# Swapping the order of the U and V gathers in the steps of a PEER expert layer

## The edit

In every step of the main loop of a layer, for each k, the U gather of the next unit is issued ahead of the V gather of the present unit. The waits, the slots and the other engines' programs stay as they are. The opening of a layer, in which unit 0 is gathered, isn't touched.

```diff
                 for lu in range(1, UNITS):
                     for k in range(TOPK):
-                        get_v(lu, k)
                         if lu + 1 < UNITS:
                             get_u(lu + 1, k)
+                        get_v(lu, k)
```

## The computation

```python
def chunk(hc):
    ...
    eidx = e1 * N_KEYS + e2
    gate = jax.nn.softmax(sc, axis=-1)
    z = jax.nn.gelu(jnp.einsum('cd,chkd->chk', hc, u_tab[eidx]), approximate=False)
    coef = (gate * z.astype(jnp.float32)).astype(hc.dtype)
    return jnp.einsum('chk,chkd->cd', coef, v_tab[eidx])
```

## The kernel as it stood

| | |
|---|---|
| time, median of 3 runs | 2634.44 us (2632.85 to 2634.78) |
| time of the profiled execution | 2637.65 us |
| its span | 2635.6 us |
| busy: TensorE, VectorE, GpSimd, ScalarE | 1690.9, 1401.7, 1097.6, 307.3 us |
| gathers (software queue) | 1,152 gathers, 604.05 MB, 59.5% of 16 engines' span |
| one gather on GpSimd | 939 ns |
| gather, issue to landing, median | 6.9 us |
| one z on VectorE | 1220 ns |

### Profiler output for the unedited kernel

The page is one execution under the profiler, slowest core; times in us unless marked ns, Lnnn a source line. Parts: engine busy times, 40 slices in busy tenths (PEclk is TensorE's granted clock), DMA queues, the critical chain, the costliest instruction groups (busy, mean ns, idle before and its releaser), DMA issues.

```text
span 2635.6 us, 23280 instructions
## 1 busy us (share of the span) xinstructions
PE 1690.9 (64%) x8416; PEld 877.0 (33%) x8416; DVE 1401.7 (53%) x3441; ACT 307.3 (12%) x589; POOL 1097.6 (42%) x1215
## 2 busy tenths in 40 slices
PE   6998754545354544699589897788545454444546
PEld 3776500000000010276389896466001010000102
DVE  1042766666666664322862634725766666666643
ACT  2211100000100000113221211012000001000000
POOL 2001566766666665300000000004666666666663
PEclk7999876667766676899789997699667666676668
DMA  8653899999999999724100002426999999999996
GB/s 358 282 205 123 337 357 371 381 372 374 383 359 385 366 387 384 264 109 159 57 1 1 1 1 106 160 79 241 366 390 357 387 366 386 362 389 365 384 365 249
DMA packets 177377, 722.65 MB, mean 274 GB/s; under 512 B 19824, under 2 KB 20336, under 8 KB 170480
## 3 DMA queue, kind: packets, MB, share of 16 engines
q0 software_dynamic: 165888, 604.05, 59.5%
q1 hardware_dynamic: 9216, 108.88, 10.5%
q10 hardware_dynamic: 2160, 8.24, 0.8%
HBM read 715.09 MB, written 6.01 MB: 274 GB/s over the span
## 4 chain that ended last, share of the span: by engine, by line
PE 36%; POOL 21%; DMA 18%; DVE 13%; issue 10%; ACT 1%; DVEq 0%; SPq 0%; POOLq 0%; ACTq 0%
POOL ARENA L1775 21%; PE ps L554 15%; DMA ARENA<-in_peer_u,CURU 14%; PE ps L675 6%; PE ps L790 5%; DVE ARENA L1380 3%; DMA ARENA<-in_peer_v,CURV 3%; DMA W<-in_w_ada 1%; PE ps L513 1%; PE ps L523 1%; DVE ST L1372 1%; PE ps L539 1%; PE ps L645 1%; DVE ARENA L1516 1%; PE ps L884 1%
## 5 line engine op out<-in xcount | busy, mean ns | idle before, releaser
L675 PE MATMUL ps<-ARENA,ST 128*32 128x512 f32 x2304 | 749.0, 881 | 563.7 <-DMA ARENA<-in_peer_v,CURV 364.7
L1775 POOL DMA_INDIRECT ARENA<-in_peer_u,CURU x576 | 540.7, 939 | 1141.3 <-DVE GX L1331 924.8
L1380 DVE SCALAR_TENSOR_TENSOR ARENA<-ARENA,ps 128x1024 f32<-128x1024 f32 x576 | 700.7, 1220 | 544.9 <-DMA ARENA<-in_peer_u,CURU 539.4
L1775 POOL DMA_INDIRECT ARENA<-in_peer_v,CURV x576 | 541.1, 939 | 364.0 <-PE ps L675 205.4
L675 PEld LDWEIGHTS ps<-ARENA,ST 128*32 128x32 f32 x2304 | 127.0, 140 | 1139.5 <-DMA ARENA<-in_peer_v,CURV 742.2
L554 PE MATMUL ps<-H,W 128*128 128x288 f32 x1024 | 261.0, 418 | 2.8 <-DVEq L1704 2.8
L554 PEld LDWEIGHTS ps<-H,W 128*128 128x128 f32 x1024 | 199.9, 196 | 58.9 <-DVEq L1704 3.0
L1023 ACT ACTIVATE GX<-GX 128x16 f32<-128x16 f32 x36 | 7.8, 216 | 1237.2 <-DVE GX L1331 1236.9
L790 PE MATMUL ps<-W 128*128 128x128 f32 (+1 forms) x1088 | 132.2, 285 | 20.6 <-DVEq L1176 20.4
L790 PEld LDWEIGHTS ps<-W 128*128 128x128 f32 (+1 forms) x1088 | 128.7, 199 | 24.1 <-DVEq L1176 23.1
L554 PE MATMUL ps<-ARENA,W 128*128 128x288 f32 x512 | 127.5, 413 | 0.0
(11 more groups left out here) (268 smaller groups left out, 1731.7 us busy)
## 6 DMA issues: line engine op xcount, KB each, us to landing
W<-in_w_ada SPq DMA_DIRECT2D x24, 2048.0 KB, 11.0
W<-in_peer_wq SPq DMA_DIRECT2D x8, 2048.0 KB, 8.1
W<-in_conv_w_in SPq DMA_DIRECT2D x6, 2048.0 KB, 14.1
ARENA<-in_peer_u,CURU POOLq DMA_INDIRECT x576, 6.9
ARENA<-in_peer_v,CURV POOLq DMA_INDIRECT x576, 6.9
W<-in_conv_w_out SPq DMA_DIRECT2D x2, 2048.0 KB, 9.9
W<-in_rwkv_wr SPq DMA_DIRECT2D x2, 2048.0 KB, 13.3
W<-in_rwkv_wk SPq DMA_DIRECT2D x2, 2048.0 KB, 9.5
```

The costliest lines, as they stand in the source:

```text
L675: m = pe.matmul(ps[QUAD * j:QUAD * (j + 1), ACC_BANK + i, :], ST[:, k, :], RVV[:, v_slot(k), i * 512:(i + 1) * 512], start=(lu % 8 == 0 an ...
L1380: v.scalar_tensor_tensor(RU[:, k % RING, :], RU[:, k % RING, :], 1.0, HROW, ALU.mult, ALU.mult, accum_out=ZB[:, u % 2, k:k + 1]).then_inc( ...
L1775: pool.indirect_dma_start(ring[:, slot, :], None, tab, bass.IndirectOffsetOnAxis(ap=idx, axis=0)).then_inc(landed[slot], 16)
```

## Measured

The kernel now needs 3.3% less time.

| | before | after |
|---|---|---|
| median of the runs compared | 2634.57 us (2632.85 to 2634.78) | 2548.63 us (2542.83 to 2551.64) |
| ratio | | 0.9673, 95% interval 0.9654 to 0.9691 |
| span of the profiled execution | 2635.6 us | 2547.9 us |
| one step of the main loop, median of 30 | 44.70 us | 42.03 us |
| issues from the U gather of k = 4 (counted) up to the V gather of k = 8 (not counted) | 7 | 9 |

The kernel is 86 us faster. The last four lines are worked out from the starts and waits of the gathers in the timelines; a step is the distance from one V gather of k = 8 to the next. 32 steps that are 2.67 us shorter make 85 us, so nearly the whole change of the time lies there.

The account below looks back on a forecast made before the run. The prediction took the loop to set the step, then the DMA engines to limit it at 43.5 us; gaining 1.1 to 1.6 us over 16 steps in two layers gives 35 to 51 us. Taking 35, it forecast 2600 us, range 2576 to 2632.

Parts of the forecast that it names:

- The step is set by this loop and not by issue or transfer: Main loop: the chain's 14.1 us plus 31.0 us for the other 25 issues make 45.1 us, the step before the change.
- The loop would then take 42.6 us: Main-loop step after the change: nine issues inside the 14.1 us chain, 23 outside taking 28.5 us, together 42.6 us.
- The chain of 14.1 us in the sum: From the U gather issued at 756.70 over landing, VectorE and matmuls to the V gather at 770.80: 14.1 us.
- The DMA engines don't allow less than 43.5 us: Transfers of a main-loop step: 16.78 MB at 386 GB/s need 43.5 us, which rules out 42.6 us.
- Landing slows until the loop and the transfers agree: Gathers in the main loop: landing was to slow until the loop's 42.6 us met the DMA engines' 43.5 us.
- 1.1 to 1.6 us a step: Gain of a main-loop step: 1.6 us against 45.1 us, 1.1 us against the mean step of about 44.6 us.
- The way to a slower kernel: V gather of k = 8 released by landing V rows: 1.24 us on 32 steps, 40 us, 2674 us; chance of slower 0.11.

## Afterwards

### Why the prediction had the way right and the size wrong

The main cause of the 86 us: the V gather of k = 8 waits for the first matmuls of its unit, these for coefficients that VectorE places behind z of k = 4 of the next unit, and that z for a U gather. This chain takes about 13.5 us in either order. The change puts two more of GpSimd's issues, the V gather of k = 4 and the U gather of k = 8, 1.24 us each, inside it instead of behind it: at the median the issues outside the chain take 28.58 us instead of 31.05, and the chain 13.40 instead of 13.56. The wait ahead of that gather fell from 5.2 to 2.5 us at the median, the step from 44.70 to 42.03 us, and there are 32 such steps: 85 us.

- *The step is set by this loop and not by issue or transfer.* Right, and shown by runs. With only the pairs of k = 4 and k = 8 swapped the kernel took 2551.96 us; with the other 14 pairs swapped and these two left, 2640.48 us, no gain at all. With the order of the gathers left alone and the coefficients placed one z earlier, which also makes the chain hold nine issues, it took 2548.37 us, the time of the change.
- *The loop would then take 42.6 us.* Nearly right: 42.03 us. The chain of 14.1 us in the sum was that of one step; the median of 32 was 13.56 us, and 13.40 after. The sum's row of 6.14 us of matmuls holds the second batch of four k too; the gather waits for the first alone, as the start of the gather shows.
- *The DMA engines don't allow less than 43.5 us.* This is the step that failed. The 386 GB/s behind it was the mean of a window of 120 us, 2.7 steps long, and in it two of the waits that the loop itself makes end (at 2383.0 and 2427.4 us), each with a hole in the traffic; the window with three of them read 368 GB/s. It was what the kernel asked for, not a limit. In slices of 2.5 us the kernel before already moved 403 to 419 GB/s outside the holes, and 410 GB/s for the 16.78 MB of a step are 40.9 us, below the loop's 42.6. The changed kernel ran at 396 to 403 GB/s over windows of 120 us. With every U gather put one more place ahead it ran at 405 to 409 GB/s with a step of 41.54 us and took 2524.41 us. So the limit lies no higher than 41.54 us a step; where it lies, no run shows.
- *Landing slows until the loop and the transfers agree.* It did not: between 440 and 900 us of the span a gather took 7.2 us at the median from issue to landing before and 6.9 us after. It slowed, to 8.6 us, in the kernel with U one more place ahead, and there it lengthened the chain to 14.75 us: the mechanism exists, but at a higher rate than the prediction had it.
- *1.1 to 1.6 us a step, of which the smaller was taken, 35 us.* With the false limit gone the same sum reads two issues of 1.24 us in each of 32 steps, 79 us, or 2555 us. The term that was too small is the gain of a step: 2.67 us measured, against 1.1. The count of 32 steps was right.
- *The way to a slower kernel: landing V rows release the gather, and each issue ahead of it costs 1.24 us.* Refuted: the kernel with that issue put ahead is faster, and placing the coefficients earlier, with all gathers issued in the old order, cut the wait to 2.5 us as well.

Two pages of the Trainium skill bear on the limit. "HBM Reference", Specifications (TRN2), says that a core streaming alone measures about 425 GB/s; by that an estimate for a step would be 16.78 / 0.425 = 39.5 us, and the trace leans to its side, with 405 to 409 GB/s held over 120 us. "DMA: Bandwidth & Descriptors", in the part "Where 436 GB/s comes from", gives about 358 GB/s as the HBM limit of each of the two cores on a stack of 716 GB/s, and says that for transfers between HBM and SBUF this side binds. For this kernel on one core the measurement differs: between 440 and 900 us already the kernel before held 375 GB/s, and the changed one 398; the measurement decides.

### What to carry to other kernels

A mean rate over a window that holds the wait in question is what the kernel asked for, not what the engines can do: read the limit from slices shorter than the wait, outside the hole, before a gain is cut off at it. When one in-order queue issues two streams, and a stream waits on a chain that starts in the other, count the issues between the start of the chain and the wait: each one moved inside is worth one issue a step until another limit is reached (the first two gave 2.67 us a step, two more gave 0.5 us, as landing slowed). Moving a link of the chain earlier on another engine has the same effect, and is a good test of whether the chain is the right one.

### What the runs showed of the hardware that was not expected

The DMA share of a window goes past 1 (1.02 and 1.03), so 0.96 to 0.99 doesn't mean that the engines are full. Gathers of 128 rows of 4 KB ran at about 410 GB/s in slices of every kernel measured here, and between 440 and 900 us landing didn't slow on the way from 375 to 398 GB/s (7.2 and 6.9 us at the median), but by 1.7 us, to 8.6 us, in the step to 407 GB/s.
